# A gated recurrence with its states computed beside the scores of the same head, and the output projection begun in its tail

## The edit

- Keys (one minus the forget gate) are scaled where they lie, in the work tiles `W[0:8]`, during the input projection, and no longer copied to `hT` after it; the difference tiles go to `hT` and to two tiles of the work memory. Each query and key tile is zeroed ahead of its first use (ScalarE and GpSimd, one tile at a time), and the first unit's difference and exponential are issued before the projection's end.
- The decay to the chunk's end is an exponential with scale -1 and a bias, four ScalarE instructions, in place of a VectorE difference and an exponential. It, the turned keys and values and the state products move from after a head's last unit to 6 to 1 turns before it. Outputs, norm and closing follow 4 to 5 turns earlier than before, and the loop has 11 more turns in place of 16.
- The last level is computed and copied as 64 by 64 per chunk; an accumulator is cleared for the first two heads alone.
- The head's sum of squares goes to the output's own bank. The gates of heads 6 and 7 get their activation inside the loop.
- The first output block is multiplied one head's tile at a time (`begun`), at turns 64, 65, 68 and 70. The high and low parts of the outputs are also made in the loop's last turns, the high parts in a tile of their own (`x_hi_c`), which `project_split_pe`, `high_tile_act` and `low_tile_dve` are now told as an argument.

```diff
@@ -110,6 +110,7 @@
         x_lo_c = over("x_lo_c", [P, DT, T], at_proj + 4 * T * 16)
+        x_hi_c = over("x_hi_c", [P, DT, T], at_proj + 4 * T * 24)
         extra = ring[:, RING:6, :].rearrange("p a (b n) -> p (a b) n", n=T)
@@ -238,7 +239,7 @@
-            return (b + (B_AOUT <= b < B_AOUT + 4)) % 2
+            return (b + (B_AOUT <= b < B_AOUT + 4) + (b >= B_COUT)) % 2
...
@@ -1211,9 +1212,10 @@
-        Dt, Et, Qs, Ks = W[0:3] + [X[8]], W[3:6] + [X[9]], W[6:9], X[0:3]
-        X_keys = extra[:, 0:3, :]
-        ACC, KD, KDT, VTc = X[3:5], W[9:11], [X[5]] * 2, [X[6]] * 2
+        H = [hT[:, i, :] for i in range(DT)]
+        Dt, Et, Qs, Ks = [W[8]] + H[0:3], [W[9]] + H[3:6], H[6:8] + [X[8]], X[0:3]
+        ACC, KD, KDT, VTc = X[3:5], [X[9], W[10]], [X[5]] * 2, [X[6]] * 2
+        keys_out = work[:, 0:CHEADS, :]
         St = [X[7]] * 2
@@ -1270,24 +1272,6 @@
...
-            for h in range(CHEADS):
-                nc.vector.tensor_scalar(hT[:, h, :], W[h], oml[:, h:h + 1], None, ALU.mult).then_inc(S("c_f"), 1)
-            dve.wait_ge(S("c_f"), 2 * CHEADS)
@@ -1300,6 +1284,23 @@
+            drain_scaled(dve, N_MIX1, B_CIN, 8, 0)
+            for i in range(8):
+                for h in (2 * i, 2 * i + 1) if i < 4 else ():
+                    f = proj[:, 8 + h, :]
+                    dve.wait_ge(S("c_sig"), h + 1)
+                    nc.vector.tensor_scalar(W[h], W[h], oml[:, h:h + 1], None, ALU.mult)
+                    nc.vector.tensor_scalar(f, f, oml[:, h:h + 1], lbv[:, h:h + 1], ALU.mult, ALU.add).then_inc(S("c_f"), 1)
+                for h in (2 * i - 8, 2 * i - 7) if i >= 4 else ():
+                    g = proj[:, 8 + h, :]
+                    dve.wait_ge(S("c_ln"), h + 1)
+                    step(nc.vector.tensor_tensor_scan(g, reset, g, 0.0, ALU.mult, ALU.add))
+                if i == 7:
+                    spread(0)
+                drain_scaled(dve, N_MIX1, B_CIN + 8 + i, 1, 16 + 2 * i)
+            dve.wait_ge(S("tile_free0"), 2 + B_KV1)
+            dve.wait_ge(S("tile_free1"), 2 + B_KV1)
             def queries(u):
@@ -1307,7 +1308,9 @@
                     return
                 n, s = 7 * h + li, LEVELS[li]
                 dve.wait_ge(S("c_e"), n + 1)
-                if n >= 3:
+                if n < 3:
+                    dve.wait_ge(S("c_silu"), CHEADS + n + 1)
+                else:
                     dve.wait_ge(S("c_s"), u - 2 - (1 if li < 3 and h > 0 else 0))
                 nc.vector.tensor_tensor(halves(Qs[n % 3], s)[:, :, 1, :], halves(proj[:, h, :], s)[:, :, 1, :],
                                         halves(Et[n % 4], s)[:, :, 1, :], ALU.mult).then_inc(S("c_q"), 1)
@@ -1319,19 +1322,16 @@
                 if li == 0:
                     if h >= 2:
                         dve.wait_ge(S("c_o"), h - 1)
-                    step(nc.vector.memset(ACC[h % 2], 0.0))
+                    else:
+                        step(nc.vector.memset(ACC[h % 2], 0.0))
                 dve.wait_ge(S("c_s"), u + 1)
-                m = lvl[li] if li < 7 else ident
-                nc.vector.copy_predicated(acc, over4(m).bitcast(I32), chunks(sbk[u % 3][:, :])).then_inc(S("c_acc"), 1)
+                scored = chunks(sbk[u % 3][:, :])
+                if li == 6:
+                    nc.vector.tensor_copy(acc[0:64, :, 64:P], scored[0:64, :, 64:P]).then_inc(S("c_acc"), 1)
+                else:
+                    m = lvl[li] if li < 7 else ident
+                    nc.vector.copy_predicated(acc, over4(m).bitcast(I32), scored).then_inc(S("c_acc"), 1)
                 dve.wait_ge(S("c_acc"), u + 1)
-            def rest(h):
-                g = proj[:, 8 + h, :]
-                last = chunks(g)[:, :, P - 1:P].broadcast_to([P, CH, P])
-                if h >= 2:
-                    dve.wait_ge(S("c_turned"), h - 1)
-                nc.vector.tensor_tensor(chunks(KD[h % 2]), last, chunks(g), ALU.subtract).then_inc(S("c_rest"), 1)
             def decayed_q(h):
                 dve.wait_ge(S("c_tail_e"), h + 1)
@@ -1350,14 +1350,14 @@
                                                in1=bank[4][:, 2 * P:3 * P], op0=ALU.mult, op1=ALU.add).then_inc(S("c_state"), 1)
             def close(h):
-                o = hT[:, h, :]
                 dve.wait_ge(S("head_rstd"), h + 1 + 20)
-                step(nc.vector.scalar_tensor_tensor(out=o, in0=o, scalar=pc("onC"), in1=rst, op0=ALU.mult, op1=ALU.mult))
-                nc.vector.tensor_tensor(o, o, proj[:, 24 + h, :], ALU.mult).then_inc(S("c_done"), 1)
-            for u in range(3):
+                step(nc.vector.scalar_tensor_tensor(out=W[h], in0=W[h], scalar=pc("onC"), in1=rst, op0=ALU.mult, op1=ALU.mult))
+                nc.vector.tensor_tensor(W[h], W[h], proj[:, 24 + h, :], ALU.mult).then_inc(S("c_done"), 1)
+            lows = {UNITS + 2: (0, 1, 2), UNITS + 6: (3, 4), UNITS + 10: (5, 6, 7)}
+            for u in range(1, 3):
                 spread(u)
-            for u in range(UNITS + 16):
+            for u in range(UNITS + 11):
                 if u + 3 < UNITS:
                     spread(u + 3)
                 if u < UNITS:
@@ -1365,14 +1365,16 @@
                 if 0 <= u - 2 < UNITS:
                     gather(u - 2)
                 for h in ended(u, 1):
-                    rest(h)
-                for h in ended(u, 5):
+                    states(h)
+                for h in ended(u, 2):
                     decayed_q(h)
-                for h in ended(u, 7):
-                    states(h)
-                for h in ended(u, 15):
+                for h in ended(u, 10):
                     close(h)
-            dve.wait_ge(S("c_done"), CHEADS)
+                if u == UNITS + 5:
+                    dve.wait_ge(S("c_o"), CHEADS)
+                    high_part(dve, 0, B_COUT + 1)
+                for t in lows.get(u, ()):
+                    low_tile_dve(dve, K_COUT, t, x_lo_c, keys_out, x_hi_c)
         def hgrn_act(act, step):
             act.wait_ge(S("c_lb"), 1)
@@ -1393,9 +1395,6 @@
                     step(nc.scalar.activation(proj[:, 24 + h, :], proj[:, 24 + h, :], ACT.Silu))
-            act.wait_ge(S("tile_free0"), 2 + B_KV1)
-            act.wait_ge(S("tile_free1"), 2 + B_KV1)
             def exps(u):
@@ -1408,45 +1407,58 @@
                     act.wait_ge(S("c_k"), n - 3)
                 nc.scalar.activation(Et[n % 4], Dt[n % 4], ACT.Exp).then_inc(S("c_e"), 1)
+            highs = {UNITS + 1: (0, 1, 2), UNITS + 5: (3,), UNITS + 9: (4, 5, 6), UNITS + 10: (7,)}
             act.preload_act_table_set(LN_EXP)
+            exps(0)
+            act.wait_ge(S("tile_ready1"), B_KV1)
             for u in range(3):
-                exps(u)
-            for h in (6, 7):
-                step(nc.scalar.activation(proj[:, 24 + h, :], proj[:, 24 + h, :], ACT.Silu))
-            act.preload_act_table_set(LN_EXP)
-            for u in range(UNITS + 16):
+                nc.scalar.activation(Qs[u], reset, ACT.Copy, scale=0.0).then_inc(S("c_silu"), 1)
+                if u < 2:
+                    exps(u + 1)
+            act.wait_ge(S("tile_free0"), 2 + B_KV1)
+            act.wait_ge(S("tile_free1"), 2 + B_KV1)
+            for u in range(UNITS + 11):
                 if u + 3 < UNITS:
                     exps(u + 3)
-                for h in ended(u, 2):
-                    act.wait_ge(S("c_rest"), h + 1)
-                    step(nc.scalar.activation(KD[h % 2], KD[h % 2], ACT.Exp))
+                if u == UN + 2:
+                    for h in (6, 7):
+                        step(nc.scalar.activation(proj[:, 24 + h, :], proj[:, 24 + h, :], ACT.Silu))
+                    act.preload_act_table_set(LN_EXP)
+                for h in ended(u, -6):
                     if h >= 2:
+                        act.wait_ge(S("c_turned"), h - 1)
                         act.wait_ge(S("c_state"), h - 1)
-                    step(nc.scalar.activation(eC[:, h % 2, :], proj[:, 8 + h, P - 1:T:P], ACT.Exp))
-                    nc.scalar.activation(proj[:, 8 + h, :], proj[:, 8 + h, :], ACT.Exp).then_inc(S("c_tail_e"), 1)
-                for h in ended(u, 4):
+                    g = proj[:, 8 + h, :]
+                    step(nc.scalar.activation(eC[:, h % 2, :], g[:, P - 1:T:P], ACT.Exp))
+                    for c in range(CH):
+                        ins = nc.scalar.activation(chunks(KD[h % 2])[:, c, :], chunks(g)[:, c, :], ACT.Exp,
+                                                   bias=chunks(g)[:, c, P - 1:P], scale=-1.0)
+                    ins.then_inc(S("c_rest"), 1)
+                for h in ended(u, -3):
                     act.wait_ge(S("c_turned"), h + 1)
                     if h >= 1:
                         act.wait_ge(S("c_o"), h)
                     step(nc.scalar.activation(KDT[h % 2], bank[2][:, :], ACT.Copy))
                     nc.scalar.activation(VTc[h % 2], bank[3][:, :], ACT.Copy).then_inc(S("c_tok"), 1)
-                for h in ended(u, 9):
+                for h in ended(u, 1):
```

(138 more changed lines are left out.)

## The computation

```python
def hgrn2_mixer(h, w_in, lower_bound, onorm, w_out):
    proj = h @ w_in
    q, f, i, g = ...                       # four times 1024 columns
    q = jax.nn.silu(q)
    log_f = jnp.logaddexp(jnp.log(lb), jnp.log1p(-lb) + jax.nn.log_sigmoid(f))
    k = -jnp.expm1(log_f)
    o = hgrn2_chunked(q, k, i, log_f)      # 8 heads
    o = rms_norm(o, onorm) * jax.nn.silu(g)
    return o.reshape(bsz, s, C_VAL_WIDTH) @ w_out

def step(state, inp):                      # one chunk of hgrn2_chunked
    q_c, k_c, v_c, g_c = inp               # g: running sum of log_f in the chunk
    dec = exp(where(incl, g_c[:, :, :, None, :] - g_c[:, :, None, :, :], -inf))
    scores = einsum('bhid,bhjd,bhijd->bhij', q_c, k_c, dec)
    o = einsum('bhid,bhde->bhie', q_c * exp(g_c), state) + einsum('bhij,bhje->bhie', scores, v_c)
    state = state * exp(g_last) + einsum('bhjd,bhje->bhde', k_c * exp(g_last - g_c), v_c)
```

## Where the time went without the edit

| | before |
| --- | --- |
| time, median of 3 runs | 1847.96 us (1847.67 to 1850.2) |
| profiled execution | 1846.96 us |
| its span | 1844.9 us |
| TensorE busy | 1664.6 us (90%) |
| VectorE busy | 940.1 us (51%) |
| ScalarE busy | 506.7 us (27%) |
| GpSimd busy | 479.0 us (26%) |
| mean granted TensorE clock | 0.953 |

### Its profile

The page is one execution under the profiler, slowest core; times in us unless marked ns, Lnnn a source line. Parts: engine busy times, 40 slices in busy tenths (PEclk is TensorE's granted clock), DMA queues, the critical chain, the costliest instruction groups (busy, mean ns, idle before and its releaser), DMA issues.

```text
span 1844.9 us, 21341 instructions
## 1 busy us (share of the span) xinstructions
PE 1664.6 (90%) x8022; PEld 1243.0 (67%) x8022; DVE 940.1 (51%) x1434; ACT 506.7 (27%) x879; POOL 479.0 (26%) x291
## 2 busy tenths in 40 slices
PE   7999987599987999999999599989987899699994
PEld 5778876388875878675444488868884787554443
DVE  6878774544446424651222423779993446422223
ACT  4332334544332110320000301444542213200002
POOL 2334440044313003120000134447661232100001
PEclk9999988799999999999999799989997999899997
DMA  5223700000002342255998522321112220569984
GB/s 215 92 91 100 263 3 1 0 1 2 1 1 87 119 160 69 91 215 222 367 366 344 182 91 91 99 83 47 47 46 91 82 90 17 223 228 363 364 318 160
DMA packets 42976, 250.60 MB, mean 136 GB/s; under 512 B 3985, under 2 KB 8081, under 8 KB 25233
## 3 DMA queue, kind: packets, MB, share of 16 engines
q1 hardware_dynamic: 30448, 202.85, 30.2%
q0 software_dynamic: 7696, 29.36, 4.5%
q10 hardware_dynamic: 4752, 17.30, 2.3%
HBM read 206.51 MB, written 41.42 MB: 134 GB/s over the span
## 4 chain that ended last, share of the span: by engine, by line
PE 74%; DVE 13%; issue 6%; ACT 4%; POOL 2%; DMA 1%; DVEq 0%; ACTq 0%; SPq 0%; POOLq 0%
PE banks L2037 12%; PE banks L301 9%; PE banks L303 9%; PE banks L302 9%; PE banks L2047 6%; PE banks L385 3%; PE banks L404 2%; PE banks L232 2%; PE banks L2062 2%; PE banks L229 1%; PE banks L393 1%; PE banks L2054 1%; PE banks L1495 1%; PE banks L1641 1%; PE banks L1663 1%
## 5 line engine op out<-in xcount | busy, mean ns | idle before, releaser
L271 POOL TENSOR_TENSOR w_lo<-ring,w_hi 128x2048 fp32r<-128x2048 f32 x49 | 231.7, 4728 | 563.6 <-DVE w_hi L259 524.9
L301 PE MATMUL banks<-x_hi,w_hi 128*128 128x512 f32 x864 | 345.4, 400 | 24.9 <-DVE x_lo L286 18.3
L303 PE MATMUL banks<-x_hi,w_lo 128*128 128x512 f32 x864 | 338.5, 392 | 0.0
L302 PE MATMUL banks<-x_lo,w_hi 128*128 128x512 f32 x816 | 319.9, 392 | 0.0
L2037 PE MATMUL banks<-ring,proj 128*128 128x512 f32 x512 | 226.4, 595 | 0.0
L301 PEld LDWEIGHTS banks<-x_hi,w_hi 128*128 128x128 f32 x864 | 163.7, 189 | 67.4 <-DVE w_lo L249 16.7
L303 PEld LDWEIGHTS banks<-x_hi,w_lo 128*128 128x128 f32 x864 | 163.5, 189 | 34.6
L302 PEld LDWEIGHTS banks<-x_lo,w_hi 128*128 128x128 f32 x816 | 154.6, 189 | 33.9 <-issue 2.4
L2037 PEld LDWEIGHTS banks<-ring,proj 128*128 128x128 f32 x512 | 94.9, 190 | 109.3 <-issue 107.1
L354 DVE TENSOR_TENSOR proj<-banks,rstd 128x512 f32<-128x512 f32 (+1 forms) x78 | 53.4, 688 | 168.9 <-PE banks L303 155.5
L2138 POOL DMA_INDIRECT proj<-sorted_rows,smalli x16 | 15.9, 991 | 402.9 <-ACTq L1968 398.7
(11 more groups left out here) (439 smaller groups left out, 2858.1 us busy)
## 6 DMA issues: line engine op xcount, KB each, us to landing
ring<-in_wst SPq DMA_DIRECT2D x69, 1024.0 KB, 5.0
ring<-in_moe SPq DMA_DIRECT2D x32, 2048.0 KB, 9.6
ring<-in_moe SPq DMA_DIRECT2D x32, 1024.0 KB, 11.3
sorted_rows<-proj ACTq DMA_DIRECT2D x32, 512.0 KB, 9.2
proj<-sorted_rows SPq DMA_DIRECT2D x28, 512.0 KB, 4.4
sorted_rows<-con POOLq DMA_DIRECT2D x1, 12288.0 KB, 54.6
xT<-in_x SPq DMA_DIRECT2D x4, 512.0 KB, 8.7
proj<-in_wst SPq DMA_DIRECT2D x2, 1024.0 KB, 8.6
```

The source lines that it names most:

```text
L271: nc.gpsimd.tensor_tensor(w_lo[side(b)][:, :], ring[:, b % RING, :], w_hi[side(b)][:, :], ALU.subtract).then_inc(S("w_split"), 1)
L301: nc.tensor.matmul(bk[:, :], wh[:, t, sl], x_hi[:, t, :], start=(t == 0), stop=False)
L302: nc.tensor.matmul(bk[:, :], wh[:, t, sl], low[:, t, :], start=False, stop=False)
L303: mm = nc.tensor.matmul(bk[:, :], wl[:, t, sl], x_hi[:, t, :], start=False, stop=(t == DT - 1))
```

## On the chip

The edit saved 0.65% of the run time.

| | before | after |
| --- | --- | --- |
| time, median of 4 runs | 1848.53 us (1847.67 to 1850.2) | 1834.37 us (1832.37 to 1837.7) |
| ratio, 95% interval | | 0.9935 [0.9916, 0.9954] |
| span of the profiled execution | 1844.9 us | 1833.0 us |
| last input matmul ends, to first score | 1232.6 to 1241.7: 9.1 us | 1230.6 to 1234.8: 4.2 us |
| first to last score (the loop) | 1241.7 to 1382.5: 140.8 us | 1234.8 to 1384.3: 149.5 us |

The kernel became 14.2 us faster (0.65%), where 34 us were forecast. The table adds up to the two spans: 4.9 us won at the start, 8.7 lost in the loop, 22.3 won in the tail, 8.6 lost behind it, 9.9 us in all; the other 2.0 us of the 11.9 between the spans lie ahead of the recurrence (an attention stage's first matmul, at 702.7 us before and 701.3 after, is already 1.4 us earlier, where both programs are the same).

A forecast was written before the change was run, and what follows sets the result against it. The prediction took VectorE to set the recurrence's pace, with TensorE close behind. Savings of 5 us at the start, 8 beside the scores and 21 in the tail made 34 us, from 1848 to 1814 us, range 1802 to 1829.

The forecast's parts named there:

- The start, 5 us: Before the recurrence: with the key multiplications in the input projection, the first score was expected about 5 us earlier.
- The key multiplications moved into the projection, 21 us of VectorE that nothing waits for: In the input projection: eight moved multiplications at 2.67 us each, beside a TensorE that never waits; no loss counted.
- VectorE sets the loop's pace before the change: In the recurrence: VectorE is busy 36.76 of 37.70 us for two heads, TensorE close behind with 36.19.
- VectorE's savings (8.5 us, counted as 8) shorten the loop: Beside the scores: VectorE loses the rest-decay differences and six accumulator clears, about 8.5 us; 8 us counted as saved.
- The tail, 21 us: Last scores to second output block: 38.6 us falls to about 17 to 18 us, so 21 us are saved.
- Nothing changes behind the tail: After the second output block's start: the prediction's sum, 5 + 8 + 21, has no term for this stretch.
- The way to the other side, 5 us of waits a head opened by the earlier state work: TensorE's stream: state work, gate activations and moved multiplications open 40 us of waits, giving about 1854 us; slower 0.04.

## Looking back

### Why the prediction was wrong

**The main cause.** The change moved the states and outputs of the heads forward, and with that put three things of one head's start in the same place: the closing of the head before last on VectorE (1.43 us alone), the decayed queries (0.69 us) and GpSimd's multiplication for the decayed keys (1.35 us). The gate's multiplication, last step of the closing, grew from 0.69 to 1.64 us, the next unit's difference and query product came late on VectorE, and all engines waited in turn: the stretch from first to last score, forecast to fall by 8 us, grew from 140.8 to 149.5 us. With the closing alone moved three turns later the loop took 136.7 us in place of 149.5 and the kernel 1823.27 us in place of 1834.37. This is 11.1 of the 20 us by which the forecast of 1814 us was missed. How much of it is GpSimd's overlap and how much the mere row of other work on VectorE stays open: with GpSimd's multiplication cut to 8 columns the loop took 143.3 us, and TensorE's stands were still 0.5 to 0.9 us in most heads.

**The second cause.** The shorter tail (from the last score to the second output block) brought the fetch of the third output block's weights within 2.8 us of two copies of the memory's keys and values, 2 MB together. The fetch took 9.7 us in place of 5.1, TensorE stood 4.70 us for these weights' low part and then ran 14 matmuls at the slower of its two clock levels (granted 0.50). With the copies behind the fetches the stand was 0.47 us and the kernel took 1828.15 us, 6.2 us less. With both moves it took 1815.83 us. That this lies near 1814 us is in part luck: the kernel before, timed beside it, took 1845.92 us, so that the gain was 30.1 us and not 34, and in it a loop only 4.0 us shorter, where 8 were counted, stands beside a tail that gave more than its 21.

Step by step:

- *The start, 5 us.* Right: first score 4.2 us behind the projection in place of 9.1.
- *The key multiplications moved into the projection, 21 us of VectorE that nothing waits for.* Right in effect, mis-sized: they took 1.00 us each, 8.0 us in all, and their neighbours fell from 2.67 to 2.15 us, so VectorE had only about 4 us more to do. TensorE stayed full.
- *VectorE sets the loop's pace before the change.* Right: with half of the memory's key and value matmuls, which fill TensorE's time between the units, left out, the kernel before kept its loop at 140.7 us, with TensorE busy 16 us less.
- *VectorE's savings (8.5 us, counted as 8) shorten the loop.* This is the step that failed. The work did go (VectorE is busy 131.0 us in place of 137.3), but the loop grew by 8.7 us. The forecast counted what was removed from VectorE's sum and took the new places of the rest as free. Units run only three or four ahead of each other, and the decayed queries and the closing in a row, 3.03 us as they ran beside GpSimd's multiplication, emptied that supply, however low the sum is. The count of 8 us was too large besides: with the closing moved and the stands gone from the middle heads, the loop took 136.7 us, 4.1 less than before, since TensorE then worked without a gap, 17.1 us a head. Of the 8.7 us, some is also work that came from the tail: the loop now holds eight heads' turned keys, values and state products in place of seven, and seven heads' outputs and sums in place of six.
- *The tail, 21 us.* Right: 22.3 us, with the first block's 32 instructions filling the gaps at full clock.
- *Nothing changes behind the tail.* Never written, only assumed, by leaving it out of the sum; 8.6 us were lost there. The 4.70 us in place of 0.3, 14 matmuls at about 0.2 us too much each (2.8 us), and a later wait for a low part of 3.65 us in place of 2.04 make 8.8 us.
- *The way to the other side, 5 us of waits a head opened by the earlier state work.* This other way also named two gate activations put into the recurrence and the moved multiplications. That waits would open in TensorE's stream at each head was right, with too large a size: 1.2 to 1.6 us in five heads and 4.7 us in the last. The causes it named were not the ones: with the state work left in its new place and the closing alone moved, the stands of the five heads went; behind the two activations and their table loads TensorE stood once, for 0.62 us; the moved multiplications held TensorE up nowhere. It was held to be unlikely and given nothing in the sum.

On the shared time of VectorE and GpSimd the Trainium skill's page "SBUF — State Buffer", section "Who interferes with whom", says that a VectorE instruction with two SBUF inputs contends with a GpSimd instruction that reads SBUF, and that the port pair which the two share is an exclusive lock. The trace agrees: the gate's multiplication, begun 0.26 us after GpSimd's, ended 0.55 us after it, and took 1.64 us in place of 0.69. With GpSimd's multiplication cut to 8 columns it ended 0.55 us after GpSimd's next operation, and took 1.15 us. The kernel before showed this price already, at the decayed queries (L1338) of its last head, which take 0.69 us in the kernel after:

```profile
1386.84 1.26 POOL L1478 TENSOR_TENSOR work<-work,hT 128x512 f32<-128x512 f32 x1 [8.46 <-ACT proj L1426]
1386.86 1.78 DVE L1338 TENSOR_TENSOR proj<-proj 128x512 f32<-128x512 f32 x1 [1.20 <-ACT proj L1426]
```

On the fetch, the page "DMA: Bandwidth & Descriptors" of the Trainium skill, section "Issuing engines are not separate DMA queues", says that transfers end up on the same 16 engines and interleave. The trace agrees: here the two copies and the fetch were issued by one engine, and the fetch behind the copies took 9.7 us, ahead of them 5.3 us.

### What to carry to other kernels

When work is taken off the limiting engine and the rest is given new places in a software pipeline, draw up what each engine has in each turn, not only its sum for a round: a forecast needs the longest run of other work between two units, and what GpSimd runs beside it; in the profile before the change, an operation that takes 1.78 us where others of its shape take 0.69 us is a sign to look for. And when a stretch gets shorter, look at which transfers were spread over it; those that leave at its start and at its end now meet, and the urgent one should be issued first.

### What was not expected of the hardware

- A VectorE operation that is held back by GpSimd shows as busy: 1.64 us for 0.69 us of work, with no idle time beside it. VectorE's busy sum in the loop fell by 3.4 us (131.0 to 127.6) when the closing was only moved.
- Less work on TensorE did not make the loop shorter, and made some of the rest slower: in the changed kernel, with half of the memory's key and value matmuls left out, the loop took 150.4 us in place of 149.5, its granted clock fell from 0.97 to 0.90, and eight score instructions behind a stand of 3.00 us took 1.71 us in place of 1.05.
